# Output projection in pairs by seven products of halves, in a two-layer decoder step on 8 cores

## The edit

Chunks 0 and 1 of the output projection stay direct, in the PSUM tiles of the down projection. Chunks 2 to 15 go in seven pairs by seven products, each over half of the 16 slices and half of the 1170 columns. The functions of the down projection are made general for that (`ph` is the phase; the "R" products of slices beyond the seven exist for "D" alone). The rows of the output weights are put into the order of the mixer slots. The x tiles have eight places in place of fourteen. In the opening, tile dc is requested when tile dc - 4 has landed, and the third to fifth weight chunks wait for tiles 9, 13 and 15 instead of 5, 10 and 15.

```diff
     def x_tile(phase, dc):
         if phase[0] == "O":
-            k = (dc % 14 + 9) % 14
-            return bigF[:, k * W:(k + 1) * W]
+            o = 3 * 4 * (HD + 1) + (dc + 3) % 8 * W
+            return bigF[:, o:o + W]
...
+    def sums_room(ph):
+        return sD, uD, tb0[:, 0:HD] if ph[0] == "O" else vD
...
             if dc == 15:
...
+            elif dc > 3:
+                sp.wait_ge(*x_in[dc - 4].at("start"))
...
             if 1 < n < 5:
-                pool.wait_ge(*x_in[5 * n - 5].at("start"))
+                pool.wait_ge(*x_in[(9, 13, 15)[n - 2]].at("start"))
...
+        def pair_first(ph, dc):
...
+            pair_product("P1", ph, dc, pair(c), vq(ph, dc, 0, 0), rows_of(act_quarter(ph, 0, 0)), True)
+        def pair_middle(ph, dc):
...
+            pair_product("P7", ph, dc, pair(p7), sums_of(ph, S3), rows_of(act_sum(ph, 1)), True)
+            if ph[0] == "D":
...
+                pair_product("R22", ...)
+            pe.wait_ge(*dve_done.at("S2", *ph, dc))
+            pe.wait_ge(*act_done.at("s", *ph, dc))
...
+            pair_product("P6", ph, dc, pair(c), sums_of(ph, S2), rows_of(act_sum(ph, 0)), False)
...
+            pair_product("P2", ph, dc, pair(p2), vq(ph, dc, 0, 1), rows_of(act_quarter(ph, 1, 0)), True)
+            if ph[0] == "D":
...
+                pair_product("R11", ...)
+            pe.wait_ge(*act_done.at("u", *ph, dc))
...
+            pair_product("P5", ph, dc, pair(c), sums_of(ph, S1), rows_of(act_quarter(ph, 0, 1)), False)
+        def pair_late(ph, dc):
...
+            pe.wait_ge(*act_done.at("v", *ph, dc))
+            pair_product("P3", ph, dc, pair(c), sums_of(ph, S4), rows_of(act_quarter(ph, 1, 1)), False)
...
+            pe.wait_ge(*dve_done.at("pC22", *ph, dc))
...
+            pair_product("P4", ph, dc, pair(p7), vq(ph, dc, 1, 1), rows_of(act_sum(ph, 2)), False)
+        def all_pairs(ph):
+            pair_first(ph, 2)
+            pair_middle(ph, 2)
+            for dc in range(4, 16, 2):
+                pair_first(ph, dc)
+                pair_late(ph, dc - 2)
+                pair_middle(ph, dc)
+            pair_late(ph, 14)
...
-            for dc in range(16):
+            for dc in range(2):
                 key = ("O", l, dc)
                 first = landed(*key)
-                ps = tile(key, (dve_done, ("ev",) + key))
+                ps = side_tile(key, dc, (dve_done, ("ev",) + key))
...
+            all_pairs(("O", l))
...
+        def pair_copies(ph, done):                       # ScalarE
+            s_room, u_room, v_room = sums_room(ph)
             for dc in range(2, 16, 2):
                 if dc > 2:
+                    act.wait_ge(*dve_done.at("xC11", *ph, dc - 2))
+                pair_copy("s", "P1", ph, dc, s_room)
                 if dc > 2:
+                    act.wait_ge(*dve_done.at("ev", *ph, dc - 1))
                 done(dc - 2)
+                pair_copy("u", "P6", ph, dc, u_room)
                 if dc > 2:
+                    act.wait_ge(*dve_done.at("xC22", *ph, dc - 2))
+                pair_copy("v", "P5", ph, dc, v_room)
             done(14)
...
+            def outputs_done(dc0):
+                for dc in (dc0, dc0 + 1):
+                    act.wait_ge(*dve_done.at("ev", "O", l, dc))
+                    x_done(2 * l + 1, dc, "n2g", x_tile(("O", l), dc), hB[:, dc, :], tb1)
+            pair_copies(("O", l), outputs_done)
...
+        def pair_phase(ph, norm):                        # VectorE
+            pair_sums(ph, 2)
+            activation_sums(ph, 0)
+            if ph[0] == "O":
+                activation_sums(ph, 1)
+            x_add(ph, 0, norm)
+            if ph[0] == "D":
+                activation_sums(ph, 1)
+            activation_sums(ph, 2)
+            x_add(ph, 1, norm)
+            activation_sums(ph, 3)
+            for dc in range(2, 16, 2):
+                pair_add(ph, dc, norm)
```

More of the change, by code:

```diff
@@ L367, in w_cols, with extent, pair_loads @@
         return wd[l, col0 // 128, :, row0:row0 + nk * 128]
+    def extent(ph):
+        if ph[0] == "O":
+            return 0, 16, 16
+        return DOWNS[ph[1]][ph[2]] + (SEVEN[ph[1]][ph[2]],)
+    def pair_loads(ph, wd):
+        l, (f0, nf, ks) = ph[1], extent(ph)
+        out = []
+        for dc in range(2 if ks else 16):
+            out.append(((*ph, dc), w_cols(wd, l, f0 * 128, nf, dc * 128), nf, None))
+        for dc in range(2 if ks else 16, 16, 2):
+            for side, kh, freed in ((0, 0, "P6"), (1, 0, "P7"), (1, 1, "P4"), (0, 1, "P3")):
+                out.append((("V", *ph, dc, side, kh), w_cols(wd, l, (f0 + kh * ks // 2) * 128, ks // 2, (dc + side) * 128), ks // 2, (freed, *ph, dc)))
+            for side, freed in ((1, "R21"), (0, "R12")) if nf > ks else ():
+                out.append((("V", *ph, dc, side, 2), w_cols(wd, l, (f0 + ks) * 128, nf - ks, (dc + side) * 128), nf - ks, (freed, *ph, dc)))
+        return out
     loads = []
@@ L389, in _emit @@
                         loads.append((("W", l, f, side, kh), w_cols(w_up_d, l, kh * 1024, 8, side * D_FF + f * 128), 8, (freed, l, f)))
[L390 to L400, removed]
+            loads += pair_loads(("D", l, part), w_down_d)
     place = weight_ring([(key, nk, freed or key) for key, _, nk, freed in loads])
@@ L409, in flat, with vq, act_quarter, act_sum @@
         return w.rearrange("p a b -> p (a b)")
-    def vq(l, part, dc, side, kh):
-        first = place[("V", l, part, dc, side, kh)][0]
-        n = SEVEN[l][part] // 2 if kh < 2 else DOWNS[l][part][1] - SEVEN[l][part]
+    def vq(ph, dc, side, kh):
+        f0, nf, ks = extent(ph)
+        first = place[("V", *ph, dc, side, kh)][0]
+        n = ks // 2 if kh < 2 else nf - ks
         return wr[:, first:first + n, :]
-    def act_quarter(l, part, kh, half):
-        n = SEVEN[l][part] // 2
+    def act_quarter(ph, kh, half):
+        n = extent(ph)[2] // 2
         return mixR[:, kh * n * W:(kh + 1) * n * W].rearrange("p (a b) -> p a b", b=W)[:, :, half * HD:half * HD + HD]
-    def act_sum(l, part, j):
-        n = SEVEN[l][part] // 2
-        room = arB if part == 0 else big[:, 16 * T:]
+    def act_sum(ph, j):
+        n = extent(ph)[2] // 2
+        room = big[:, 0:3 * 8 * (HD + 1)] if ph[0] == "O" else arB if ph[2] == 0 else big[:, 16 * T:]
         return room[:, j * n * (HD + 1):(j + 1) * n * (HD + 1)].rearrange("p (a b) -> p a b", b=HD + 1)[:, :, 0:HD]
-    def act_rest(l, part, half):
-        f0, nf = DOWNS[l][part]
-        return [act_slot(f)[:, half * HD:half * HD + HD] for f in range(f0 + SEVEN[l][part], f0 + nf)]
+    def act_rest(ph, half):
+        f0, nf, ks = extent(ph)
+        return [act_slot(f)[:, half * HD:half * HD + HD] for f in range(f0 + ks, f0 + nf)]
     def halves_of(ps):
         return ((ps[:, 0:H0], 0, H0), (ps[:, 512:512 + HD - H0], H0, HD - H0))
+    def sums_room(ph):
+        return sD, uD, tb0[:, 0:HD] if ph[0] == "O" else vD
+    def before_pairs(ph):
+        if ph[0] == "O":
+            return [pe_done.at("B", ph[1], 5)] * 3
+        f = UPS[ph[2]][1] - 1
+        return [pe_done.at(name, ph[1], f) for name in ("P5", "P3", "P4")]
     def dpairs(dc):
@@ L516, in x_pairs @@
         def x_pairs(phase, norm):
+            ahead = 8 if phase[0] == "O" else 4
             for dc in range(0, 16, 2):
@@ L520, in x_pairs @@
                 x_store(phase, dc + 1)
-                if dc + 4 < 16:
+                if dc + ahead < 16:
                     for k in (dc, dc + 1):
@@ L525, in x_pairs @@
                             sp.wait_ge(*act_done.at("h", norm, k))
[L526 to L537, removed]
+                        x_load(phase, k + ahead)
         for l in range(DEPTH):
@@ L561, in _ @@
             sp.wait_ge(*pe_done.at("B", l, 5))
-            for dc in range(5, 14):
+            for dc in range(5, 8):
                 x_load(("O", l), dc)
@@ L567, in _ @@
                 sp.dma_start(out=vecs[:, 0:NVM], in_=vecs_d[l + 1, :, 0:NVM]).then_inc(*mvec_in[l + 1].hit("v"))
-            x_stream(("O", l), 2 * l + 1)
+            x_pairs(("O", l), 2 * l + 1)
             def states_out(sg):
@@ L824, in down, with pair_product @@
             ins.then_inc(*pe_done.hit(*key))
-        def down_product(name, l, part, dc, ps, lhsT, rhs, start):
+        def pair_product(name, ph, dc, ps, lhsT, rhs, start):
             for k in range(len(rhs)):
@@ L831, in down_product @@
                                     skip_group_check=not start)
[L832 to L843, removed]
-            c, _, _, _ = dpairs(dc)
-            landed("V", l, part, dc, 0, 0)
-            claim((2 * c, 2 * c + 1), (dve_done, ("ev", "D", l, part, dc)))
-            down_product("dP1", l, part, dc, pair(c), vq(l, part, dc, 0, 0), rows_of(act_quarter(l, part, 0, 0), n), True)
@@ L849, in down_middle, with rows_of, sums_of @@
-        def down_middle(l, part, dc):
-            n = SEVEN[l][part] // 2
+            if rhs:
+                ins.then_inc(*pe_done.hit(name, *ph, dc))
+        def rows_of(a):
```

(197 more changed lines are left out.)

29 lines of the change are left out of this document (6 added, 23 removed).

## What the kernel has to compute

```python
def hybrid_layer(x, ...):
    h = rmsnorm(x, norm1_g)
    proj = einsum('btd,de->bte', h, w_in)               # D_IN = 4352
    # three mixers: pooling, short gated convolution, Conformer convolution
    mix = concatenate([y_pool, y_sconv, y_cconv], -1)   # 2048 wide
    x = x + einsum('btd,de->bte', mix, w_out)           # output projection, 2048 x 2048
    h2 = rmsnorm(x, norm2_g)
    up = einsum('btd,df->btf', h2, w_up)                # 2 x 5632
    up_c, new_ffn = causal_dwconv(st_ffn, up, ffn_conv_w)
    act = silu(up_c[..., :D_FF]) * up_c[..., D_FF:]
    x = x + einsum('btf,fd->btd', act, w_down)
    return x, new_pool, new_sconv, new_cconv, new_ffn
# two layers, one last rmsnorm; all of it for the prompt and for the samples
```

## The kernel as it stood

| | |
|---|---|
| time, median of 3 (lowest, highest) | 2952.14 us (2951.33, 3080.07) |
| profiled execution: time, span of the slowest core | 2953.92 us, 2952.4 us |
| TensorE matmul busy | 2861.7 us, 97% |
| VectorE busy | 1905.5 us, 65% |
| ScalarE busy | 950.8 us, 32% |
| chain that ended last | PE 87%, DVE 5%, issue 4%, DMA 2% |
| mean granted TensorE clock | 0.991 to 0.992 on all cores |

### Its profile

The page is one execution under the profiler, slowest core; times in us unless marked ns, Lnnn a source line. Parts: engine busy times, 40 slices in busy tenths (PEclk is TensorE's granted clock), DMA queues, the critical chain, the costliest instruction groups (busy, mean ns, idle before and its releaser), DMA issues.

```text
span 2952.4 us, 55827 instructions; the slowest of 8 cores (2949.4 to 2952.4 us)
## 1 busy us (share of the span) xinstructions
PE 2861.7 (97%) x20812; PEld 1950.5 (66%) x20832; DVE 1905.5 (65%) x2284; ACT 950.8 (32%) x1604; POOL 310.5 (11%) x590
## 2 busy tenths in 40 slices
PE   5999999899999999999989999998999999999998
PEld 2555555577767777767745555556776777777655
DVE  4886434988853588885558653378887447888313
ACT  4212123244510245533322212234443104444103
POOL 0000000111111111111100000001111111111000
PEclk8999999999999999999999999999999999999999
DMA  8543596355579855559875348844555886554763
GB/s 212 115 92 70 128 212 123 60 77 80 98 138 185 132 83 76 77 106 179 173 143 119 61 85 195 171 81 62 87 78 110 181 166 97 78 86 68 189 124 131
DMA packets 144757, 349.08 MB, mean 118 GB/s; under 512 B 19844, under 2 KB 48380, under 8 KB 143100
## 3 DMA queue, kind: packets, MB, share of 16 engines
q0 software_dynamic: 85152, 191.14, 45.4%
q1 hardware_dynamic: 49872, 145.68, 16.2%
q10 hardware_dynamic: 9468, 8.68, 1.2%
HBM read 461.07 MB, written 64.94 MB: 178 GB/s over the span
## 4 chain that ended last, share of the span: by engine, by line
PE 87%; DVE 5%; issue 4%; DMA 2%; ACT 1%; SPq 1%; DVEq 0%; ACTq 0%
PE ps L769 36%; PE ps L684 18%; PE ps L830 15%; PE ps L952 9%; PE ps L822 6%; PE ps L745 1%; DVE sb_ar L1320 1%; PE ps L998 1%; DMA sb_mix<-xT 1%; DVE sb_big L1353 1%; DVE sb_ar L1696 1%; DMA sb_ar<-st_cconv 1%; SPq L487 1%; PE ps L991 1%; DVE sb_big L1358 0%
## 5 line engine op out<-in xcount | busy, mean ns | idle before, releaser
L769 PE MATMUL ps<-sb_big,sb_ws 128*128 128x293 bf16 x4992 | 674.2, 289 | 0.2 <-DVE sb_ar L1696 0.2
L1320 DVE SCALAR_TENSOR_TENSOR sb_ar<-sb_ar,sb_vecs 128x1040 f32<-128x1040 f32 (+1 forms) x752 | 570.8, 821 | 31.2 <-ACT sb_ar L1097 16.4
L769 PEld LDWEIGHTS ps<-sb_big,sb_ws 128*128 128x128 bf16 x4992 | 488.6, 98 | 148.6 <-issue 0.8
L684 PE MATMUL ps<-sb_big,sb_wr 128*128 128x390 bf16 (+6 forms) x3157 | 543.4, 331 | 5.3 <-DVE sb_ar L1602 2.0
L769 PE MATMUL ps<-sb_big,sb_wr 128*128 128x293 bf16 x3744 | 517.6, 290 | 13.2 <-DVE sb_big L1358 13.2
L684 PEld LDWEIGHTS ps<-sb_big,sb_wr 128*128 128x128 bf16 x3168 | 303.0, 98 | 230.6 <-issue 13.1
L769 PEld LDWEIGHTS ps<-sb_big,sb_wr 128*128 128x128 bf16 x3744 | 367.5, 98 | 125.6 <-issue 13.9
L617 POOL DMA_DIRECT2D sb_wr<-w_up x332 | 175.3, 532 | 1131.8 <-PE ps L769 828.1
L1103 ACT ACTIVATE sb_ar<-ps 128x586 f32<-128x586 f32 x234 | 154.3, 659 | 367.3 <-PE ps L769 279.6
L1097 ACT ACTIVATE sb_ar<-sb_ar,sb_vecs 128x1040 f32<-128x1040 f32 (+1 forms) x188 | 218.4, 1162 | 138.8 <-DVE sb_ar L1696 71.4
L952 PE MATMUL ps<-sb_mix,sb_wr 128*128 128x390 bf16 x1536 | 255.9, 328 | 0.0
(11 more groups left out here) (143 smaller groups left out, 2770.5 us busy)
## 6 DMA issues: line engine op xcount, KB each, us to landing
sb_wr<-w_up POOLq DMA_DIRECT2D x312, 256.0 KB, 5.7
sb_wr<-w_in POOLq DMA_DIRECT2D x68, 512.0 KB, 6.2
sb_hR<-xres SPq DMA_DIRECT2D x48, 585.0 KB, 8.7
xres<-sb_hR SPq DMA_DIRECT2D x48, 585.0 KB, 8.1
xres<-sb_big SPq DMA_DIRECT2D x32, 585.0 KB, 10.4
sb_big<-xres SPq DMA_DIRECT2D x30, 585.0 KB, 16.9
sb_wr<-w_out POOLq DMA_DIRECT2D x32, 512.0 KB, 10.0
sb_wr<-w_down POOLq DMA_DIRECT2D x56, 192.0 KB, 6.8
```

The source lines that it names most:

```text
L684: ins = pe.matmul(ps[:, p0:p0 + n], lhsT=wr[:, first + k, :], rhs=src[:, k, c0:c0 + n], start=(k == 0), stop=(k == 15))
L769: ins = pe.matmul(ps[:, p0:p0 + HC // 2], lhsT=lhsT[:, k, :], rhs=rhs[:, k, c0:c0 + HC // 2], start=start and k == 0, stop=k == 7, skip_gr ...
L1320: v.scalar_tensor_tensor(out=d, in0=ext[:, at[t]:at[t] + dn], scalar=V((wname, t), ci), in1=d, op0=MUL, op1=ADD).then_inc(*dve_done.hit("c ...
```

## Timing with the edit

The kernel now needs 0.55% more time.

The changed kernel takes 2966.91 us in the median, against 2952.14 us before: the ratio is 1.0055, 95% interval 1.004 to 1.007, or about 16 us slower (the medians are 14.8 us apart). The execution profiled before took 1.8 us more than its median and the one after 2.0 us less, so this account covers 11 of the 14.8 us; where the rest lies stays open.

What follows compares the result with a forecast made beforehand. TensorE was taken to bound both output projections, with most of its 26 us saving lost to the other engines' loop. Rounds +3, ends +2, PSUM banks +4, opening -3 took 2952 to 2958 us, put at 2955; range 2932 to 2968.

Steps and rivals of the forecast that it cites:

- The round: Output projection, each pair: 14.1 us of TensorE work inside a 16.5 us loop of the other engines, about 2.4 us waiting.
- The sum of the rounds: Output projections of both layers: a pair costs some 0.5 us more than before, about +3 us for twelve rounds.
- The clock: Output projections: regular TensorE pauses draw its lower clock, fourteen pairs cost some 70 us more, 3025 us; over 2% slower 0.02.
- The ends: Output projections: +2 us for uncovered ends of both chains, +4 us for PSUM banks the first chunk and up projection await.
- The opening: Start of the kernel: x tiles in order and weights later give back 2 to 3 us of a 3.8 us wait.
- the last step: Whole kernel: the sum of 2958 us lowered to a likeliest 2955 us because some handoffs will overlap.

## Review

### Why the forecast had the mechanism and missed the size

**The main cause.** Seven products save TensorE 12.9 us in each output projection, 25.8 us in both, and the kernel gets 15 to 16 us slower. The largest part of the cause is that TensorE waits 2.2 to 2.6 us before the fifth product (P5) of each pair after the first, with handoffs 14.7 us in layer 0 and 14.8 in layer 1: these 29.5 us alone eat up the saving. Another 6.8 us of waits where the stages begin and end and 4.7 us of products at TensorE's lower clock come on top, and an earlier end of the opening gives 5.8 us back. The wait before P5 closes a loop: the fifth product, ScalarE's copy of its result, VectorE's additions and weight sums, the residual addition that finishes the pair, ScalarE's two squares and two scalings, the copy that frees the next fifth product. It took 16.55 us a round where TensorE had 14.1 us of work and two direct chunks had taken 16.0. With ScalarE's copy put ahead of the squares and scalings, nothing else changed, the round fell to 14.30 us, TensorE no longer waited for that copy, and the kernel took 2953.3 instead of 2966.9 us, though some cores then waited up to 8.5 us behind the stage for its last stores. With one addition of 1.37 us moved out of VectorE's part the round fell to 15.63 us and the kernel took 2951.8 us.

**The round was right.** It was read from the down projection that already worked this way: 126.1 ns a matmul, so 14.1 us a pair, and a loop of 16.5 us with 2.4 us of waiting. The traces show 14.14, 16.55 and 2.4. The Trainium skill, page "TensorE: Matmul & The Clock Gate", Part 2, "Back-to-back issue gap", gives the isolated gap of warm matmuls as the columns over 2.4 GHz and 2.5 ns; the rows, with a weight load for every matmul, have 126.1 ns for 292.5 columns, 4.2 ns above the columns' 121.9, so the trace agrees nearly.

**The sum of the rounds had two errors that nearly cancel.** Half a microsecond more a pair was put down as 3 us for twelve rounds. Twelve times 0.5 is 6, and by the waits measured it is 29.5 less 12 x 1.84 us of saved work, 7.4 us. But the first pair of each stage has no such wait and keeps its saving, which no term of the forecast counts: twice 1.84 us less 0.4 us of short waits, 3.3 us in both layers. Together the pairs cost 4.1 us. That the term of 3 us came near this is luck.

**The clock was set aside as all or nothing: this step failed.** The forecast had the pauses draw TensorE's lower clock only as a rare case that costs 70 us, and put it at nothing in its sum. It came, but short: after some of these waits the sixteen matmuls of the fifth product took 3.6 us from start to start in place of 2.0, 1.6 us each time, at a granted clock of 0.66 over the 5 us around it. In the slowest core there were three such, in two stages 4.7 us; the other cores had two to five, partly spread over two products, and no core had one in this stage before the change. The Trainium skill, page "TensorE: Matmul & The Clock Gate", Part 1, has the clock at either 1.2 or 2.4 GHz, with the lower one as the default that activity lifts. The trace agrees on the two levels: the granted clock is 0.50 within the slowed product and 1.00 behind it, and 0.66 is the mean of a stretch that holds both.

**The ends were right in sum.** Forecast were 6 us for the ends of both chains and for PSUM banks. Measured: 1.7 us at the first chunk in layer 0 only, whose banks the projection before it still held, and 2.6 and 2.5 us at the ends of the two layers, 6.8 us.

**The opening was undersized.** It gave back 5.8 us between the slowest cores of the two profiled executions, and 4.9 us in the mean of all eight, instead of 2 to 3. Put alone on the kernel before, it let the second stage start 3.8 us earlier in the mean and moved the spans from 2949.4 to 2952.4 us to 2944.9 to 2947.5 us; with only the weights held back they were 2944.6 to 2949.2 us, so most of it is weight traffic moved out of the way of the tiles that TensorE waits for. The forecast looked at the wait for one tile, 3.8 us, and took a part of it.

**And the last step had no row behind it: it failed too.** The sum gave 2958 us and was moved to 2955 because "some handoffs will overlap". The round, forecast at 16.5 us with its handoffs in series, took 16.55: no handoff overlapped. Starting from the forecast of 3 us slower, one adds 3 us for this step, 4.7 for the clock, 1.1 for the pairs and 0.8 for the ends, and takes off 2.8 for the opening. That gives 9.8 us, of the 11.0 between the profiled executions; the rest is not accounted for.

### What to carry to other kernels

When a stage gets cheaper for the bounding engine, add up the loop that the other engines run once per round and compare it with the new round, not the old one. Engines that look half idle (ScalarE 48.5 of 136 us in this stage) can still set the pace if their work stands in series; so the copy that releases the bounding engine goes ahead of work that nobody waits for yet. And once the loop is short, look for what comes last next: here it was the landing of the stage's last stores, up to 8.5 us.

### What the runs showed of the hardware

With one addition taken out of VectorE's part of the loop, waits of 1.3 to 1.7 us in every round were followed by no slowed product in any of the eight cores, where waits of 2.2 to 2.6 us in the changed kernel, otherwise the same stage, were followed by slowed products in all eight, two to five times a core. Waits of about 2 us went either way: those of 1.9 us in the changed kernel were followed by none, and with ScalarE's copy put first a wait of 1.99 us was followed by slowed products in some cores and not in others. The granted clock of three stretches, the second of them inside the first, in the kernel after (columns: stretch, length, busy time and count of PE, PEld, DVE, ACT, POOL, granted clock, DMA share, GB/s):

```profile
427.00:432.00 5.00, 4.55 (x24) 3.06 (x25) 0.10 (x1) 1.02 (x4) 0.00 (x0) 0.66 1.07 178
428.40:429.40 1.00, 1.00 (x6) 0.62 (x5) 0.00 (x0) 0.00 (x0) 0.00 (x0) 0.50 1.11 184
432.00:440.00 8.00, 8.00 (x65) 6.15 (x64) 7.58 (x13) 0.73 (x3) 1.05 (x2) 1.00 0.90 157
```

The price of such a pause is thus not its length alone: a wait of 2.24 us that the lower clock followed cost 4.0 us with its handoff. Which of the waits it follows differs from core to core, and what decides it was not tried.
